# Every third slot of tile 1 is weighted and summed on VectorE

## What was changed

Slots `g` of tile 1 with `g % 3 == 2` (43 of 128) no longer go through the diagonal and TensorE. ScalarE makes one weight per token for them (Gelu, then times the gate), and VectorE multiplies the row of `v` by it and adds it to `acc`, a tile in SBUF. VectorE does so for the slots of a group after the dots of the following group (`late`), or at the drain; the slot is free when its sum is done (`summed`). The drain of tile 1 adds `wide` and `acc`. The semaphores count TensorE's and VectorE's slots apart, and the scratch that the compiler keeps in SBUF for DMA descriptors is set to 8192 bytes of a partition.

```diff
+ON_DVE = frozenset(g for g in range(128, 256) if g % 3 == 2)
+WCOL = 16
...
+        wgts = sb("wgts", [P, WCOL])
+        acc = sb("acc", [P, D])
...
+        def n_pe(g):
+            return sum(i not in ON_DVE for i in range(g))
+
+        def n_dve(g):
+            return sum(i in ON_DVE for i in range(g))
+
+        def wait_free(engine, g):
+            if g < RING:
+                engine.wait_ge(used, 1)
+            elif g - RING in ON_DVE:
+                engine.wait_ge(summed, n_dve(g - RING + 1))
+            else:
+                engine.wait_ge(used, 1 + n_pe(g - RING + 1))
...
-                    pool.wait_ge(used, g + 1)
+                    wait_free(pool, g)
                     pool.indirect_dma_start(ring[:, g % RING, :], None, a["uv"],
...
-                pe.wait_ge(dia, g + 1)
+                pe.wait_ge(dia, n_pe(g + 1))
...
-                        pe.sem_inc(used, RING)
+                        pe.sem_inc(used, 1)
...
                     for i in range(n):
-                        products(t, k + i)
+                        if t * SLOTS + k + i not in ON_DVE:
+                            products(t, k + i)
...
-                act.wait_ge(used, g + 1)
+                wait_free(act, g)
...
-                act.wait_ge(wgt, g + 1)
+                act.wait_ge(wgt, n_pe(g + 1))
...
+            def weight_of(g):
+                s, n = g % RING, n_dve(g + 1)
+                t, k = divmod(g, SLOTS)
+                act.wait_ge(gate_done, QH * t + k // (SLOTS // QH) + 1)
+                act.wait_ge(dot, g + 1)
+                af(acts[:, 1, s:s + 1], acts[:, 0, s:s + 1], ACT.Gelu).then_inc(gel, 1)
+                if n > WCOL:
+                    act.wait_ge(summed, n - WCOL)
+                act.wait_ge(gel, g + 1)
+                c = (n - 1) % WCOL
+                af(wgts[:, c:c + 1], acts[:, 1, s:s + 1], ACT.Copy, scale=gate[:, t, k:k + 1]).then_inc(ready, 1)
...
-                        spread_gate(g)
-                        weigh(g)
+                        if g in ON_DVE:
+                            weight_of(g)
+                        else:
+                            spread_gate(g)
+                            weigh(g)
...
+            late = []
+
+            def add_up(g):
+                n, s = n_dve(g + 1), g % RING
+                c = (n - 1) % WCOL
+                dve.wait_ge(ready, n)
+                v_row = ring[:, s, D:2 * D]
+                if n_dve(g) == n_dve(g // SLOTS * SLOTS):
+                    ve.tensor_scalar(acc[:, :], v_row, wgts[:, c:c + 1], None, ALU.mult).then_inc(summed, 1)
+                else:
+                    dve.wait_ge(summed, n - 1)
+                    ve.scalar_tensor_tensor(out=acc[:, :], in0=v_row, scalar=wgts[:, c:c + 1], in1=acc[:, :],
+                                            op0=ALU.mult, op1=ALU.add).then_inc(summed, 1)
...
                     dots(t, k, n)
+                    for g in late:
+                        add_up(g)
+                    late = [g for g in range(t * SLOTS + k, t * SLOTS + k + n) if g in ON_DVE]
...
-                    dve.wait_ge(used, RING + (t + 1) * SLOTS)
-                    dve.wait_ge(dot, (t + 1) * SLOTS)
-                    ve.tensor_copy(h2[:, t, :], wide[:, :]).then_inc(drained, 1)
+                    for g in late:
+                        add_up(g)
+                    late = []
+                    last = (t + 1) * SLOTS
+                    dve.wait_ge(used, 1 + n_pe(last))
+                    dve.wait_ge(dot, last)
+                    if n_dve(last) > n_dve(t * SLOTS):
+                        dve.wait_ge(summed, n_dve(last))
+                        ve.tensor_tensor(h2[:, t, :], wide[:, :], acc[:, :], ALU.add).then_inc(drained, 1)
+                    else:
+                        ve.tensor_copy(h2[:, t, :], wide[:, :]).then_inc(drained, 1)
...
-    nc = _bacc.Bacc("TRN2", target_bir_lowering=False, num_devices=1)
+    nc = _bacc.Bacc("TRN2", target_bir_lowering=False, num_devices=1, dynamic_dma_scratch_size=8192)
```

More of the change, by code:

```diff
@@ L400, in build @@
         dot, gel, wgt, dia, used = sem("dot"), sem("gel"), sem("wgt"), sem("dia"), sem("used")
+        ready, summed = sem("ready"), sem("summed")
         drained, fsq, fdone, out_done = sem("drained"), sem("fsq"), sem("fdone"), sem("out_done")
```

## What the kernel has to compute

```python
def block(args):                       # 128 tokens at a time
    xb, idxb, gb = args
    ub = jnp.take(u, idxb, axis=0)
    act = jax.nn.gelu(jnp.einsum('td,thkd->thk', xb, ub), approximate=False)
    vb = jnp.take(v, idxb, axis=0)
    return jnp.einsum('thk,thkd->td', gb * act, vb)
```

## Where the time went without the edit

| what | value |
|---|---|
| median of 3 runs | 2061.41 us |
| the profiled execution, its own time | 2069.17 us |
| its span | 2067.4 us |
| TensorE matmul busy | 1799.0 us (87%) |
| VectorE busy | 1102.8 us (53%) |
| ScalarE busy | 815.9 us (39%) |
| GpSimd busy | 552.3 us (27%) |
| moved by DMA | 644.60 MB, of which the gathers 536.90 MB |
| granted TensorE clock, mean | 0.958 |

### One profiled run, no edit

One profiled execution on the slowest core, in us unless ns is written; L12 is line 12 of the kernel. 1 busy time (PEld: TensorE's weight loads), 2 busy tenths in 40 slices (PEclk: granted clock), 3 DMA queues, 4 the chain that ended last, 5 costly groups with the idle time before them and its releaser, 6 DMA issues.

```text
span 2067.4 us, 18957 instructions
## 1 busy us (share of the span) xinstructions
PE 1799.0 (87%) x5776; PEld 1066.6 (52%) x5776; DVE 1102.8 (53%) x2941; ACT 815.9 (39%) x2080; POOL 552.3 (27%) x516
## 2 busy tenths in 40 slices
PE   7999898998888889888999999879987768787786
PEld 5458787887544444344567666535552323222222
DVE  3004534113776888845533443566778887554444
ACT  2113225102443444455555553444444544433333
POOL 0000000001243334323333223333333334333332
PEclk9999999999999999999999999999999889999999
DMA  5322222354999999988999999999999999999997
GB/s 228 109 68 95 72 76 88 126 189 158 393 366 357 382 394 397 389 338 315 369 355 366 353 367 411 351 381 373 376 362 355 354 364 387 420 421 422 421 421 302
DMA packets 92949, 644.60 MB, mean 312 GB/s; under 512 B 10288, under 2 KB 11440, under 8 KB 16944
## 3 DMA queue, kind: packets, MB, share of 16 engines
q0 software_dynamic: 73728, 536.90, 65.4%
q1 hardware_dynamic: 18544, 104.39, 13.4%
q10 hardware_dynamic: 576, 2.10, 0.3%
HBM read 641.26 MB, written 2.10 MB: 311 GB/s over the span
## 4 chain that ended last, share of the span: by engine, by line
PE 54%; DMA 21%; DVE 14%; ACT 6%; issue 4%; POOL 1%; ACTq 0%; DVEq 0%; SPq 0%; POOLq 0%
PE bank L507 29%; PE wide L516 21%; DMA arena<-in_uv,arena 21%; DVE arena L961 4%; DVE arena L1147 2%; DVE arena L1144 2%; DVE arena L1166 1%; ACT diag L747 1%; PE wide L615 1%; DVE ys L1151 1%; POOL arena L484 1%; ACT acts L744 1%; PE bank L529 1%; PE bank L631 1%; ACT arena L817 0%
## 5 line engine op out<-in xcount | busy, mean ns | idle before, releaser
L516 PE MATMUL wide<-arena,diag 128*128 128x512 f32 x2048 | 999.7, 632 | 213.8 <-ACT diag L747 213.7
L484 POOL DMA_INDIRECT arena<-in_uv,arena x512 | 552.1, 1078 | 1492.5 <-PE wide L516 949.5
L961 DVE CUSTOM_DVE_ANT_0 arena<-arena 128x1024 f32<-128x1024 f32 x512 | 614.8, 1223 | 353.8 <-DMA arena<-in_uv,arena 352.6
L516 PEld LDWEIGHTS wide<-arena,diag 128*128 128x128 f32 x2048 | 392.2, 200 | 758.9 <-ACT diag L747 383.9
L507 PE MATMUL bank<-hT,W 128*128 128x256 f32 (+2 forms) x1600 | 408.2, 411 | 6.9 <-ACT ys L838 4.5
L507 PEld LDWEIGHTS bank<-hT,W 128*128 128x128 f32 x1600 | 309.4, 194 | 110.3 <-issue 74.0
L744 ACT ACTIVATE acts<-acts 128x1 f32<-128x1 f32 x512 | 102.7, 200 | 617.3 <-DVE acts L961 616.7
L747 ACT ACTIVATE diag<-diag,acts 128x128 f32<-128x128 f32 x512 | 205.6, 401 | 48.7 <-ACT acts L744 1.9
L738 ACT ACTIVATE diag<-cst,arena 128x128 f32<-128x128 f32 x512 | 198.2, 387 | 0.1
L507 PE MATMUL bank<-mx,W 128*128 128x256 f32 x512 | 115.2, 379 | 0.7 <-ACT mx L897 0.7
L507 PEld LDWEIGHTS bank<-mx,W 128*128 128x128 f32 x512 | 97.1, 190 | 25.6 <-issue 13.8
(11 more groups left out here) (154 smaller groups left out, 1060.3 us busy)
## 6 DMA issues: line engine op xcount, KB each, us to landing
W<-in_w_in SPq DMA_DIRECT2D x52, 1024.0 KB, 5.0
W<-in_w_pq SPq DMA_DIRECT2D x16, 1024.0 KB, 6.9
W<-in_w_br SPq DMA_DIRECT2D x24, 512.0 KB, 5.8
W<-in_w_out SPq DMA_DIRECT2D x8, 1024.0 KB, 7.8
arena<-in_uv,arena POOLq DMA_INDIRECT x512, 9.6
W<-in_w_kv SPq DMA_DIRECT2D x4, 1024.0 KB, 13.3
hT<-in_xT SPq DMA_DIRECT2D x4, 512.0 KB, 9.4
arena<-in_x SPq DMA_DIRECT2D x4, 512.0 KB, 6.2
```

The lines of the kernel that those rows point to most:

```text
L484: pool.indirect_dma_start(ring[:, g % RING, :], None, a["uv"], bass.IndirectOffsetOnAxis(ap=idx[:, t, k:k + 1], axis=0))\
L516: last = mm(wide[:, 512 * c:512 * c + 512], diag[:, s, :], ring[:, s, D + 512 * c:D + 512 * c + 512], start=False, stop=False, skip_group_ ...
L961: ve.tensor_tensor_reduce(ring[:, s, 0:D], ring[:, s, 0:D], h2[:, t, :], 1.0, 0.0, ALU.mult, ALU.add, acts[:, 0, s:s + 1]).then_inc(dot, 1)
```

## A guess before measuring

TensorE was taken to set the pace, DMA close behind. Gains of 19 us (1006 to 1245 us), 4 us ahead and 2 us after, less 3 us at tile 1's end, gave 22 us: 2040 us, between 2022 and 2062 us.

## Measured

Run time went up by 0.57%.

| | before | after |
|---|---|---|
| median | 2064.15 us (11 runs, 2057.93 to 2071.11) | 2076.19 us (11 runs, 2067.94 to 2085.17) |
| ratio after / before | | 1.0057, 95% interval 1.0038 to 1.0076 |
| profiled execution, its span | 2069.17 us, 2067.4 us | 2085.17 us, 2083.3 us |
| accumulator of tile 0, 1, 2, 3 drained, from | 903.9, 1358.1, 1735.9, 2058.8 us | 900.5, 1369.6, 1755.9, 2074.8 us |
| tile 1, from drain to drain | 454.2 us | 469.1 us |

The change made the kernel 12 us slower. The profiled execution of after is the slowest of its eleven, so its 16 us above before are a little too many. Most of them arise in tile 1, 14.9 us; tile 2 took 8.5 us longer as well, tile 3 took 4.0 us less, and tile 0 was drained 3.4 us earlier. (Tile 1's last product in the kernel before lies just ahead of the drain at 1358 us, and not about 1325 us as stated further up.)

The account below looks back on a forecast made before the run.

Parts of the forecast that it names:

- What bounds the stage: Tile 1, 1006 to 1245 us: TensorE sets the pace, busy 236.99 of 239 us, with DMA close behind at 365 GB/s.
- What taking 43 slots from TensorE brings: Tile 1: 74 us less TensorE work; DMA limits the gain from 1006 to 1245 us to 17 to 32, taken as 19.
- That the sums fit on VectorE: Tile 1: 43 added sums of about 1.28 us, 55 us, fit on VectorE, which is busy 96.06 of 239 us.
- the strongest way to a slower end: Ring: slots freed after the following group's dots, 1 us lost at each of 43, 2085 us; chance of slower 0.13.

## Afterwards

### Why the prediction was wrong

The prediction was 2040 us, 22 us faster, in a range of 2022 to 2062 us. Measured were 2076 us, 12 us slower (ratio 1.0057, interval 1.0038 to 1.0076).

**The main cause.** VectorE makes the sum of a slot behind the dot products of the following group, and these wait for that group's rows to land. The slot, and with it the next gather (GpSimd issues them in order), is so freed by the landing of later gathers. With the sums moved ahead of the next group's dots and nothing else changed, the kernel took 2031 us in place of 2076 (ratio to before 0.9833), and tile 1 took 430.1 us in place of 469.1. With each sum right behind its own group's dots it took 2029 us. So the place of the sums is worth some 46 us, and it alone decides between a gain and a loss.

**How it works here.** GpSimd gathers the rows of each slot (1 MB) into a ring of six places. Gather g+6 takes the place of slot g. Tile 1 has 48 groups of two slots and 8 of four, and the next group must land before g is free. If g closes a pair, the next pair ends at g+2, and only g+3 to g+5 can be under way when gather g+6 is asked for; if g opens a pair, only g+4 and g+5; ahead of a group of four, one or none. By the plan, 14 of the sums leave three, 16 two, 7 one and 5 none, and the last sum stands at the drain. That is too few: a gather of 1.05 MB takes 2.5 us at the 421 GB/s that were moved where only gathers are left, and lands 8.6 us after its issue (the median of tile 1 before), so three or four must be under way (an estimate from these two). In the trace one such wait lasted 18.2 us, with no gather in flight at its end, and all waits for sums made 244 us of tile 1. In the kernel before, a slot's products need no later group.

**What bounds the stage** (right, for the kernel before): TensorE sets the pace with the DMA engines close behind. In the changed kernel neither does: TensorE's busy time fell from 236.99 to 207.33 us in a stretch of 239 us, and the DMA rate from 365 to 340 GB/s. The prediction's sum went wrong by holding that what the one gives up must go to the other; it has no term for the event that frees a slot.

**What taking 43 slots from TensorE brings** (right in mechanism, a little small): 22 us were expected as net gain, 19 of them from 1006 to 1245 us, where the DMA rate was to rise from 365 to near 392 GB/s. With the sums in place and slots freed in time, 37 and 39 us were measured (2031 and 2029 us against 2068), and with the sums cut to one column ahead of the dots 43 us (ratio 0.9793). The rate rose to 402 and 412 GB/s in the first two, which by the same working is 22 and 27 us in place of 19. Tile 1 took 24.1 and 31.1 us less than in the kernel before, from drain to drain in the profiled executions. The rest lies where the prediction had put nothing: tile 3 took 4.4 and 3.5 us less, and tile 0 was drained 5.4 and 10.1 us earlier, ahead of every changed sum, for which no cause is shown (with the smaller scratch alone it was 3.8 us earlier too). The Trainium skill (DMA: Bandwidth & Descriptors, section Bandwidth) measures 425 GB/s for 16 MB moved by a single core whose neighbour is idle; this case's trace agrees in its last stretch, 421 GB/s before. The prediction also looked at tile 1 only up to 1320 us, where its drain is at 1358 us.

**That the sums fit on VectorE** (right for its load, incomplete for its order): 42 sums of 1281 ns each, as forecast at 1.28 us, and VectorE is busy for 116 of 239 us. Their length is not free where they stand behind the next group's dots: cut to one column there they gave 17 us. Ahead of those dots the cut gave 8 us, which is not clear of the noise.

**The failed step.** The prediction named this very release behind the next group's dots, as the strongest way to a slower end: one microsecond lost at each of 43 slots, with the TensorE gain eaten by DMA, 2085 us. But its sum has no term for it, and a slower end was given a chance of 0.13. Measured, the term is some 46 us. The row that would have raised it was not weighed: a gather took 9.15 us to land in the chain of waits of before, and six places were all there were. That 2085 us is near the measured 2076 is in part luck: 43 us with no gain left would be 2104 us from 2061, so the figure holds only with some 20 us of gain kept, and the cost at each slot was an assumption.

**Rivals.** The descriptor scratch of 8192 bytes alone gave a ratio of 1.0001 (0.9988 to 1.0015). The granted TensorE clock was lower in tile 1 of the changed kernel (0.93 from 905 to 1315 us, before 0.99), where TensorE idles more; but it was 0.92 with each sum behind its own group's dots, in a kernel 47 us faster, so it does not explain the loss. GpSimd's own work on a gather did not grow (1065 ns each, before 1078). The late release added to the kernel before, with no work moved, cost 8 us (ratio 1.0039, 1.0020 to 1.0058), far less than 46: alone, 96.2 us of waits for it stood mostly where GpSimd had waited for products. In the changed kernel TensorE no longer sets the pace, and the late release takes up its whole relief as a new wait.

What stays open: tile 2 also took 8.5 us longer in the profiled execution of the changed kernel (386.3 against 377.8 us), against 4 us or less in every other run. No run was made to tell whether that is the late release's after-effect or that one execution, the slowest of eleven.

### What to carry to other kernels

When a buffer's last reader moves to another engine, write down which event frees the buffer now, and whether that event itself waits for a transfer that comes later. A ring then works as if it were smaller by those transfers; compare the number that can still be under way with the landing time over the time of one transfer. If the limits that were read before are both slack after the change, look at the waits of the engine that issues the transfers, and try the order of two lines before giving up the change. The Trainium skill (Perfetto Trace Analysis, section Optimization Strategy) reads the same gap repeated on the engine that should be full as a possible lack of buffer space; this trace agrees only in part, since with the same six places the order of release alone was worth 46 us.

### What the runs showed of the hardware

Gathers of 8 KB rows and weight loads together reached 412 GB/s over 239 us, close to the 421 GB/s of gathers alone, with the DMA share at 0.99. In the kernel before, a share of 0.94 went with 365 GB/s: the share rose by 5%, the rate by 13%, so the share before understated the headroom. Tile 3, where nothing was changed, took 318.5 to 319.4 us from drain to drain in the five profiles of kernels that hold `acc`, and 322.8 to 322.9 us in the three that do not (before, the smaller scratch alone, the late release alone). From 1850 to 2000 us, where only gathers are left, the five moved 427 GB/s and the three 421; why was not looked for.
